# Down projection of the first network, turns two and three, as seven products of quarter blocks

### Which function is being tuned?

```python
D_MODEL = 1024; SEQ = 512; D_FF = 4 * D_MODEL
...
u2 = rms_norm(x, ln2[i]) * (1.0 + scale2) + shift2
hid = jnp.square(jax.nn.relu(u2 @ w_up[i]))
x = x + gate2 * (hid @ w_down[i])
...
```

### What does the change do?

A down unit multiplies, for each pair of weight blocks along the contraction, a 2 by 2 arrangement of weights (two contraction blocks, two output blocks) by a 2 by 2 arrangement of activations (two contraction blocks, two halves of 256 tokens). Before, that is 8 block products. After, in turns two and three, it is 7 products of 256 columns, of which four use plain weights and three use sums of weights; four use plain activations (one of them held as the difference `tval`) and three use the sums `ehi`/`elo`. VectorE forms the sums of weights in place in `raw` and in `sraw`, and each is split in high and low like the weights. The results are combined in the banks `a` to `d` (G and X in turn), with four copies by ScalarE (`keep`) taken between products.

```diff
-            with turns(pe, 3, t, {"n": 8, "g0": 4, "g1": 4, "g2": 4, "g3": 4, "op": KB}):
-                slab(4, KB)
+            def fast_unit(src, ext, n=PAIRS, each=None):
...
+                stationary = {
+                    1: lambda w, e, f, j: w[:, 2 * j, m0], 2: lambda w, e, f, j: w[:, 2 * j, m1],
+                    3: lambda w, e, f, j: w[:, 2 * j + 1, m0], 4: lambda w, e, f, j: e[:, 2 * j, :],
+                    5: lambda w, e, f, j: w[:, 2 * j + 1, m1], 6: lambda w, e, f, j: e[:, 2 * j + 1, :],
+                    7: lambda w, e, f, j: f[:, j, :]}
...
+                into = {1: a, 2: b, 3: c, 4: a, 5: d, 6: b, 7: a}
...
+                    for j in pairs:
+                        w, wlow = stationary[m](wh, sh, dh, j), stationary[m](wl, sl, dl, j)
+                        r, rlow = moving[m](rh, xh, j), moving[m](rl, xl, j)
+                        pe.matmul(into[m], w, r, start=(j == 0 and not more), stop=False, skip_group_check=more)
+                        pe.matmul(into[m], w, rlow, start=False, stop=False, skip_group_check=more)
+                        last = pe.matmul(into[m], wlow, r, start=False, stop=(j == n - 1), skip_group_check=more)
...
+                if each is not None:
+                    pe.wait_ge(act_ready, each.now(4 * (n - 1) + 1))
+                    product(1)
+                    pe.wait_ge(act_ready, each.now(4 * (n - 1) + 2))
+                    product(2)
+                    product(3, range(n - 1))
+                    product(5, range(n - 1))
+                    pe.wait_ge(act_ready, each.now(4 * (n - 1) + 3))
+                    product(3, range(n - 1, n))
+                    pe.wait_ge(act_ready, each.now(4 * n))
+                    product(5, range(n - 1, n))
...
+                pe.wait_ge(s_low, t["sl"].now())
+                pe.wait_ge(copied, t["cp"].now(1))
+                product(4)
+                if each is None:
+                    product(5)
+                pe.wait_ge(copied, t["cp"].now(2))
+                product(6)
+                pe.wait_ge(copied, t["cp"].now(3))
+                product(7)
...
+                for u in range(4):
+                    fm_unit(ahi, alo)
+                for u in range(4):
+                    fast_unit((hhi, hlo), (ehi, elo), each=t["op"] if u == 0 else None)
+            slab(4, KB)
```

VectorE's part of one turn, in the order of its queue:

```diff
+            def other_sums(s):
+
+                w, (e, f) = unit_view(raw[s]), s_parts(sraw)
+                dve.wait_ge(s_low, t["sl"].now())
+                link(tt(even(e), even(w)[:, :, P:2 * P], even(w)[:, :, 0:P], ALU.subtract))
+                tt(odd(e), odd(w)[:, :, 0:P], even(e), ALU.subtract)
+                tt(f, odd(w)[:, :, P:2 * P], even(e), ALU.subtract).then_inc(sums_ready, 1)
...
+            def first_tile(u, s):
...
+                tt(sq[:, 0, :], gs[:, 0, :], gs[:, 0, :], ALU.mult).then_inc(v0_ready, 1)
...
+                tt(tval[:], sq[:, 0, second], sq[:, 0, first], ALU.subtract).then_inc(t_ready, 1)
+                part_low(hlo[:, 2 * u, first], sq[:, 0, first], hhi[:, 2 * u, first])
+                part_low(hlo[:, 2 * u, second], tval[:], hhi[:, 2 * u, second])
+
+            def second_tile(u, s):
...
+                tt(sq[:, 1, :], gs[:, 1, :], gs[:, 1, :], ALU.mult).then_inc(v1_ready, 1)
...
+                tt(evals[:, u, 0], sq[:, 1, second], tval[:], ALU.subtract).then_inc(t_ready, 1)
+                tt(evals[:, u, 2], sq[:, 1, second], sq[:, 0, second], ALU.subtract)
...
+                tt(evals[:, u, 1], sq[:, 1, first], evals[:, u, 0], ALU.subtract).then_inc(t_ready, 1)
+                part_low(hlo[:, 2 * u + 1, :], sq[:, 1, :], hhi[:, 2 * u + 1, :])
+                part_low(elo[:, u], evals[:, u], ehi[:, u])
+
+            def up_unit(u, s):
+
+                if u in (1, 2, 3):
+                    unit()
+                if u == 3:
+                    sums_low(s ^ 1)
+                first_tile(u, s)
+                if u in (2, 3):
+                    weight_sums(s, 32)
+                second_tile(u, s)
+
+            def down_unit(u, s, gain):
...
+                if u == 0:
+                    unit()
+                    sums_low(s ^ 1)
+                if u == 1:
+                    link(first_sum(s, 48))
+                if u in (1, 2):
+                    sums_low(s ^ 1)
+                if u == 1:
+                    other_sums(s)
+                done(3)
+                stt(x0[:, first], c[:, first], g0, x0[:, first], ALU.mult, ALU.add).then_inc(drained, 1)
...
+                tt(x0, x0, k0, ALU.add).then_inc(drained, 1)
...
+                tt(x1, x1, k1, ALU.add).then_inc(drained, 1)
...
+                if u == 0:
+                    weight_sums(s, 48)
+                else:
+                    unit()
+                done(6)
...
+                stt(x0[:, second], b[:, first], g0, x0[:, second], ALU.mult, ALU.add).then_inc(x_ready, 1)
+                if u == 0:
+                    unit()
...
+                done(PRODUCTS)
...
+                stt(dst, a[:, first].unsqueeze(1).broadcast_to([P, 2, HT]), g1, dst, ALU.mult, ALU.add)\
+                    .then_inc(x_ready, 1)
```

More of the change, by code:

```diff
@@ L60 @@
 TILES_BEFORE_UP = TILES_SCAN + 8 + 16 + 16 + 8
-TILES_BEFORE_MIX2 = TILES_SCAN + 8 + 16 + 16 + 8 + 64 + 68
+PRODUCTS, A_READ = 7, 5
+TILES_BEFORE_MIX2 = TILES_SCAN + 8 + 16 + 16 + 8 + 16 + 2 * (8 + 4 * PRODUCTS) + 16 + 68
 VECS, VROWS = 24, 77
@@ L65 @@
 HALVES = (slice(0, T // 2), slice(T // 2, T))
+HT = T // 2
+PAIRS = KB // 2
 OPS_BEFORE_OUT = KB + 2 * GROUPS + 2 * KB
@@ L85, in pool_bank, with even, odd @@
     return n % 4 if n < POOL_OF_FOUR else n % 2
+def even(view, n=PAIRS):
+    return view.rearrange("p (j e) n -> p j e n", e=2)[:, 0:n, 0, :]
+def odd(view, n=PAIRS):
+    return view.rearrange("p (j e) n -> p j e n", e=2)[:, 0:n, 1, :]
 def score_part(n):
@@ L227, in build @@
             ("xwhi", [P, UNIT], F32R), ("xwlo", [P, UNIT], F32R))
-        (hhi, hlo, gs, rr, gf, fraw0, fraw1, facc) = after_a(
+        (hhi, hlo, gs, rr, ehi, elo, sraw, shi0, slo0, shi1, slo1, kept, gf, tval) = after_a(
             "_f", ("hhi", [P, KB, T], F32R), ("hlo", [P, KB, T], F32R), ("gs", [P, 2, T]), ("rr", [P, T]),
-            ("gf", [P, KB]), ("fraw0", [P, UNIT]), ("fraw1", [P, UNIT]), ("facc", [P, 2, UC]))
+            ("ehi", [P, PAIRS, 3, HT], F32R), ("elo", [P, PAIRS, 3, HT], F32R), ("sraw", [P, 3 * T]),
+            ("shi0", [P, 3 * T], F32R), ("slo0", [P, 3 * T], F32R), ("shi1", [P, 3 * T], F32R), ("slo1", [P, 3 * T], F32R),
+            ("kept", [P, 2, T]), ("gf", [P, KB]), ("tval", [P, HT]))
+        shi, slo = [shi0, shi1], [slo0, slo1]
+        (_, _, _, _, fraw0, fraw1, facc) = after_a(
+            "_g", ("hhi_g", [P, KB, T], F32R), ("hlo_g", [P, KB, T], F32R), ("gs_g", [P, 2, T]), ("rr_g", [P, T]),
+            ("fraw0", [P, UNIT]), ("fraw1", [P, UNIT]), ("facc", [P, 2, UC]))
         fraw = [fraw0, fraw1]
+        (_, _, _, _, _, evals) = after_a(
+            "_w", ("hhi_w", [P, KB, T], F32R), ("hlo_w", [P, KB, T], F32R), ("gs_w", [P, 2, T]), ("rr_w", [P, T]),
+            ("ehi_w", [P, PAIRS, 3, HT], F32R), ("evals", [P, PAIRS, 3, HT]))
         (kF, otok, pT, qF, qaF, kaF, kiF, va, wix, score, tab64, tab32, qtok, rtmp, vt, rl, biasM, rtok, sm1, nmx,
@@ L294, in build @@
         xa_ready, half_done = sem("xa_ready"), sem("half_done")
+        sums_ready, s_high, s_low = sem("sums_ready"), sem("s_high"), sem("s_low")
+        copied, kept_used, drained = sem("copied"), sem("kept_used"), sem("drained")
+        v0_ready, v1_ready, t_ready, f_high = sem("v0_ready"), sem("v1_ready"), sem("t_ready"), sem("f_high")
         xg_ready, r4_ready = sem("xg_ready"), sem("r4_ready")
@@ L311, in unit, with four_banks, four_free, s_parts @@
             return t[:, 0:k * n].rearrange("p (k n) -> p k n", k=k)
+        def four_banks(s):
+            return [G[2], G[3], G[0], G[1]] if s else X
+        def four_free(s):
+            return [g_free[2], g_free[3], g_free[0], g_free[1]] if s else x_free
+        def s_parts(t):
+            return t[:, 0:2 * T].rearrange("p (k n) -> p k n", k=KB), t[:, 2 * T:3 * T].rearrange("p (j n) -> p j n", j=PAIRS)
+        marks = {}
         block = ctx.enter_context(nc.Block())
@@ L960, in _, with product @@
             t["op"].add(KB)
-            with turns(pe, 3, t, {"n": 8, "g0": 4, "g1": 4, "g2": 4, "g3": 4, "op": KB}):
-                slab(4, KB)
+            def fast_unit(src, ext, n=PAIRS, each=None):
+                s = next_unit()
+                (wh, wl), (rh, rl), (xh, xl) = (unit(whi[s]), unit(wlo[s])), src, ext
+                (sh, dh), (sl, dl) = s_parts(shi[s]), s_parts(slo[s])
+                first, second = HALVES
+                m0, m1 = slice(0, P), slice(P, 2 * P)
+                a, b, c, d = (bank[:, first] for bank in four_banks(s))
+                stationary = {
[3 more added lines that the diff above has]
+                    7: lambda w, e, f, j: f[:, j, :]}
+                moving = {
```

(284 more changed lines are left out.)

### Where does the old version spend its time?

The page is one execution under the profiler, slowest core; times in us unless marked ns, Lnnn a source line. Parts: engine busy times, 40 slices in busy tenths (PEclk is TensorE's granted clock), DMA queues, the critical chain, the costliest instruction groups (busy, mean ns, idle before and its releaser), DMA issues.

```text
span 2227.4 us, 28763 instructions
## 1 busy us (share of the span) xinstructions
PE 2194.7 (99%) x10988; PEld 1835.4 (82%) x10988; DVE 1297.0 (58%) x1831; ACT 858.5 (39%) x1223; POOL 25.3 (1%) x24
## 2 busy tenths in 40 slices
PE   7999999999999999999999999999999999999998
PEld 5888888888888898888888888889878778888887
DVE  5677777777673475434475344354777746434344
ACT  5655555543222342322342222234455444222224
POOL 0000000000000000000000000000001000000000
PEclk9999999999999999999999999999999999999999
DMA  7423223225543334223223322323121002232321
GB/s 254 134 83 105 96 95 108 98 76 161 179 151 106 102 118 129 95 95 101 93 90 103 105 94 95 95 95 93 48 70 39 20 31 83 95 98 98 108 85 67
DMA packets 208141, 222.10 MB, mean 100 GB/s; under 512 B 9413, under 2 KB 200330, under 8 KB 205994
## 3 DMA queue, kind: packets, MB, share of 16 engines
q1 hardware_dynamic: 206362, 210.26, 29.2%
q10 hardware_dynamic: 1680, 10.49, 1.2%
HBM read 218.57 MB, written 2.16 MB: 99 GB/s over the span
## 4 chain that ended last, share of the span: by engine, by line
PE 93%; DVE 3%; DMA 1%; issue 1%; ACT 1%; ACTq 0%; DVEq 0%; SPq 0%
PE G L561 25%; PE G L563 25%; PE G L562 25%; PE G L612 2%; PE G L613 2%; PE G L614 2%; PE X L779 1%; PE G L1066 1%; DMA araw<-in_w_ada 1%; PE X L1085 1%; PE G L575 1%; PE G L577 1%; PE G L576 1%; PE X L1049 1%; PE X L1075 1%
## 5 line engine op out<-in xcount | busy, mean ns | idle before, releaser
L561 PE MATMUL G<-ahi,whi 128*128 128x512 f32 x1472 | 584.1, 397 | 0.0
L563 PE MATMUL G<-ahi,wlo 128*128 128x512 f32 x1472 | 574.2, 390 | 0.0
L562 PE MATMUL G<-alo,whi 128*128 128x512 f32 x1472 | 573.7, 390 | 0.0
L1894 DVE TENSOR_TENSOR wlo<-raw,whi 128x2048 fp32r<-128x2048 f32 (+3 forms) x172 | 386.9, 2249 | 239.5 <-ACT whi L1226 236.5
L1226 ACT ACTIVATE whi<-raw 128x2048 fp32r<-128x2048 f32 (+3 forms) x176 | 330.1, 1875 | 442.8 <-PE G L563 423.4
L562 PEld LDWEIGHTS G<-alo,whi 128*128 128x128 f32 x1472 | 277.2, 188 | 58.0 <-issue 1.9
L563 PEld LDWEIGHTS G<-ahi,wlo 128*128 128x128 f32 x1472 | 276.7, 188 | 58.5
L561 PEld LDWEIGHTS G<-ahi,whi 128*128 128x128 f32 x1472 | 277.2, 188 | 57.7 <-issue 2.1
L561 PE MATMUL G<-hhi,whi 128*128 128x512 f32 x784 | 305.8, 390 | 0.5 <-issue 0.5
L563 PE MATMUL G<-hhi,wlo 128*128 128x512 f32 x784 | 305.0, 389 | 0.0
L562 PE MATMUL G<-hlo,whi 128*128 128x512 f32 x784 | 305.0, 389 | 0.0
(11 more groups left out here) (430 smaller groups left out, 2873.1 us busy)
## 6 DMA issues: line engine op xcount, KB each, us to landing
raw<-in_w_in SPq DMA_DIRECT2D x43, 1024.0 KB, 5.1
raw<-in_w_up SPq DMA_DIRECT2D x38, 1024.0 KB, 5.3
raw<-in_w_down SPq DMA_DIRECT2D x32, 1024.0 KB, 5.1
raw<-in_w_gate SPq DMA_DIRECT2D x22, 1024.0 KB, 5.1
braw<-in_w_ada SPq DMA_DIRECT2D x12, 1024.0 KB, 5.3
raw<-in_w_in SPq DMA_DIRECT2D x20, 512.0 KB, 4.4
araw<-in_w_ada ACTq DMA_DIRECT2D x8, 1024.0 KB, 18.1
bc<-acum_dram SPq DMA_DIRECT2D x8, 1024.0 KB, 7.0
```

What stands on the lines that cost most here:

```text
L561: pe.matmul(bank[:], wh[:, j, f], rh[:, j, :], start=(j == 0), stop=False)
L562: pe.matmul(bank[:], wh[:, j, f], rl[:, j, :], start=False, stop=False)
L563: last = pe.matmul(bank[:], wl[:, j, f], rh[:, j, :], start=False, stop=(j == k - 1))
L1894: tt(wlo[s][:, 0:n], raw[s][:, 0:n], r32(whi[s][:, 0:n]), ALU.subtract).then_inc(lo_split, 1)
```

### What were the times without the change?

| what | before |
|---|---|
| time, median of 3 | 2229.34 us |
| the profiled execution's own span | 2227.4 us |
| TensorE matmul busy | 2194.7 us (99%), 10988 instructions |
| VectorE busy | 1297.0 us (58%) |
| ScalarE busy | 858.5 us (39%) |
| chain that ended last | TensorE 93%, VectorE 3% |
| mean granted TensorE clock | 0.996 of full speed |

### What happened to the run time?

New time over old: 1.0041, so close to no change.

| what | before | after |
|---|---|---|
| time, median of 6 runs each | 2228.24 us | 2236.24 us |
| ratio of after to before | | 1.0041, 95% interval 1.0028 to 1.0053 |
| profiled execution's span | 2227.4 us | 2241.7 us |
| TensorE matmul busy, instructions | 2194.7 us, 10988 | 2199.9 us, 11276 |
| VectorE busy | 1297.0 us | 1363.2 us |

What follows compares the result with a forecast made beforehand. The prediction took TensorE to bound the kernel where the change acts. From 2229.3 us it took 6.7 us saved on matmuls and added 4 us of stalls, about 2227 us, with a range of 2220 to 2238 us.

Steps and rivals of the forecast that it cites:

- A matmul costs its distance of starts, 0.2275 us for 512 columns and 0.12 us for 256; 6.7 us saved.: TensorE in the eight down units of two turns: 10.92 us a unit becomes 10.08 us, saving 6.7 us in all.
- The last tile's low parts come late, a stall of about 1.5 us a turn.: First down unit: TensorE needs them about 5 us in, VectorE delivers at 6 to 7 us; about 1.5 us a turn.
- Later down units have a slack of 1 to 2 us at each handover; at most half a microsecond more a turn; ScalarE is far from full.: Down units after the first: handovers have 1 to 2 us to spare, so at most half a microsecond more a turn.
- The clock: TensorE's clock in the two turns: the prediction names no change of it and gives it no term.
- The strongest way to the other side, about 2235 us.: First three down units: VectorE's backlog stalls TensorE 4 to 8 us a turn; over 0.3% slower had chance 0.20.
- catch up: VectorE's queue, about 3.5 us behind over last up and first down unit, was to recover elsewhere.

### Why was the prediction wrong?

The change replaces 48 matmuls of 512 columns by 84 of 256 in each of eight down units, at the price of VectorE's sums and of copies by ScalarE. The kernel went from 2228.24 to 2236.24 us (ratio 1.0041, 1.0028 to 1.0053), and the two turns that hold these units from 174.08 to 184.49 us in the profiled executions.

**The main cause** is a chain of three queues in the second down unit of each turn. VectorE, late with its work, ends the weight sums for the third down unit at 949.1 us; ScalarE has two operations on those weights and sums (1.91 and 1.47 us) in its queue ahead of the copy of the output bank; TensorE's fourth product needs that copy and starts 4.2 us late. This costs 8.4 us in two turns and, as TensorE then runs at 1.2 GHz for 3 to 5 us (granted clock 0.50), another 3.8 us or so in the profiled execution, the slowest of its six. With the copies put ahead of those two operations and a second copy buffer, and VectorE's work unchanged, both vanish: the kernel took 2225.18 us, ratio 0.9986 (0.9976 to 0.9997), and the two turns 172.99 us. Either half alone doesn't do it: with the order alone a wait of 2.5 us stands in the third down unit, where the single buffer is still full (2233.24 us), with the buffer alone the 4.0 us stay (2235.82 us). VectorE's lateness is as needed for the loss: with the order and the buffer of the change but nearly all of the weight sums left out, the long wait shrinks to 1.2 us and the kernel took 2223.78 us.

**A matmul costs its distance of starts, 0.2275 us for 512 columns and 0.12 us for 256; 6.7 us saved.** Right. Over long runs the distances are 0.2267 and 0.120 us, which is 0.80 us a unit and 6.4 us in all; in the kernel with nearly all of the weight sums left out, 174.08 - 6.4 and its waits of 3.8 us give the measured 171.5 us of the two turns to 0.1 us. With the reordered queue and two buffers the same sum gives 172.3 us where 172.99 were measured; small delays of up to 0.3 us make the difference. The Trainium skill, in "TensorE: Matmul & The Clock Gate", section "Back-to-back issue gap", gives N/2.4 + 2.5 ns as the distance for isolated matmuls of N columns. By that formula the distances would be 0.216 and 0.109 us (an estimate from that page), and the saving 1.2 us a unit (the same estimate). The trace has 11 ns more at either width, which weighs more on 84 matmuls than on 48, and it decides.

**The last tile's low parts come late, a stall of about 1.5 us a turn.** Right in kind, somewhat short: 2.33 us a turn. The backlog starts one step earlier than I counted: TensorE already waits for the low part of the last tile but one, 0.98 us with the slower first matmul, because the split and the low part of the sums stand ahead of it in VectorE's queue. The third and fifth products' last blocks wait another 0.4 and 0.9 us. With the weight sums cut nearly to nothing 0.4 us of the 2.33 is left.

**Later down units have a slack of 1 to 2 us at each handover; at most half a microsecond more a turn; ScalarE is far from full.** This is the step that failed: the second down unit of each turn cost 4.2 us of waiting and, in the profiled execution, 1.9 us more by the clock. At the handovers of weights nothing indeed waits for long. But a seven-product unit has waits inside it: the fourth, sixth and seventh product each need a copy by ScalarE, and I followed only the weight splits. ScalarE is idle for 6.38 us, then does the two operations that stand ahead of the late copy. Its low load (40% busy) said nothing, because an operation that waits for VectorE held up the copy behind it. With 1.5 and 0.5 us a turn I had put all stalls at 4 us; they were 16.9 us in the two turns of the profiled execution. The Trainium skill, in "TensorE: Matmul & The Clock Gate", section "Architectural detail: the array is 16× 32×32, not 1× 128×128", has the queues of ScalarE and VectorE as strictly first in, first out. The trace agrees: the copy started 3.2 us after the first of the two operations, as soon as both were done.

**The clock.** The prediction put it at nothing, without a reason. Around the end of the wait of 4.0 us in the second down unit the granted clock fell to 0.50 of full speed, from 2.4 to 1.2 GHz; with the slow first matmuls that is 3.8 of the 10.4 us.

**The strongest way to the other side, about 2235 us.** Here VectorE's backlog was to pass through ScalarE's part of each weight split back to VectorE, and to stall TensorE by 8 to 16 us. The direction and the first half of the path were right, and its time is within about 1 us of what came. That it came so close is partly luck: TensorE waited for ScalarE's copy of an output bank and not for weight splits, and 3.8 of the 16.9 us were the clock's, which it didn't name. I gave it too little weight: I had counted 24.6 us of VectorE's work for the last up unit and the first down unit, 21 us of TensorE's time, and then let the queue "catch up" without following what stood behind it, in any queue, at each moment.

### What carries over to other kernels?

When work is moved to engines with low average load, write out each queue in order over the stretch where the backlog is, and ask of each entry what its predecessor waits for; a short operation that TensorE needs must stand ahead of the preparation of the next unit. An entry that is moved forward also needs a free destination: here the reorder alone took 6.1 us off the two turns, and 11.5 us with a second buffer. And an arithmetic saving of an eighth is worth what the distances of starts leave of it (7% of a down unit's matmul time), 6.4 us here, so that one wait of 4 us a turn turns it into a loss.

### What did the runs show of the hardware?

- The clock didn't fall with every wait. With the waits of 4.0 us the granted clock fell to 0.50: in one turn 1.1 us after the matmuls had started again, which then ran at it for 3.3 us; in the other while TensorE still waited, and the matmuls ran at it for 4.7 us. With waits of 2.5 us (the kernel with the reordered queue) it stayed at 1.00. A wait that held up TensorE by 4.2 us thus cost about 6 us.
- At full clock the first 256-column matmul after a wait takes 0.38 us instead of 0.28, and the next starts 0.22 us after it instead of 0.12. This holds for every wait of the two turns in these traces, down to one of 0.14 us.
- Two VectorE operations on different data in one queue follow each other closer than their durations: 0.69 us operations that don't depend on each other start 0.61 us apart, ones that need the result of the one before 0.72 us.
